# Storing the rows of every 512 KB weight unit interleaved by 16 in device memory

## The chip, the cores and the metric

The kernel runs on all 8 cores of one Trainium2 chip. The metric is the device time of one execution in microseconds, that of the slowest core; before the change it is 442.87 us, the median of three runs (442.77 to 443.36).

## What is computed

One layer of a hybrid decoder on 512 positions of width 2048, in float32. A single input projection feeds an attention branch (16 query heads, 4 key heads, window 128, a sink per head) and a gated linear recurrence (RG-LRU); both are gated, projected back, merged, projected once more and normed.

```
proj = x @ w_in
q, k, v, g_attn, x_rnn, g_rnn, m_attn, m_rnn = jnp.split(proj, SPLIT_POINTS, axis=-1)
attn = sliding_window_attention(q, k, v, sinks, rel_bias)
y_attn = (attn * jax.nn.silu(g_attn)) @ w_attn_out
h = rg_lru(causal_depthwise_conv(x_rnn, conv_w, conv_b), w_r, b_r, w_i, b_i, lru_lambda)
y_rnn = (h * jax.nn.silu(g_rnn)) @ w_rnn_out
mixed = jax.nn.sigmoid(m_attn) * y_attn + jax.nn.sigmoid(m_rnn) * y_rnn
out = mixed @ w_out
return layer_norm(DEEPNORM_ALPHA * x + out, ln_g, ln_b)
```

## The kernel before

The sequence is dealt out: each core owns 64 of the 512 positions (`OWN`). The recurrence needs all positions up to its own, so each core computes `x_rnn` for the whole prefix, with x and the weights split into a high and a low part and three matmuls for each product (lines 964 to 966, weights in `wx_hi` and `wx_lo`). Everything else is computed for the 64 own positions only: there the 64 columns of x are the stationary operand and the weights stream through TensorE (line 1018, `own_unit`). Nothing passes between cores; every core reads all the weights from its own copy in device memory.

All large inputs are cut into units of 128 rows by 1024 floats, 512 KB, each of which lies in one piece in device memory. There are 256: 3 of x with the first weights (`first_units`), 7 of x (`x_units`), 8 of the key and value weights (`kv_units`), 30 of the recurrence's input weights (`wx_units`) and 208 of the other weights (`own_units`). A unit lands in one slot of the ring `raw` of 18 slots; late in the program, once the prefix of x is no longer needed, 16 more slots are laid over it (`raw_more`).

`STREAM` is the list of units in the order of their loads, worked out at build time from the order of the steps, `STEPS`. SyncE goes through it: for each unit it waits until the slot is free (`slot_free`), mostly for a count of finished items from TensorE (`items_done`), and issues the load (line 403). Row p of the unit goes to partition p. A few small loads lie between: the recurrence's gate weights (`gate_raw`, 128 KB each, lines 406 and 409), constants and masks. The bias rows of the attention and the norm's parameters go by GpSimd's queue. The last steps of the program, `("T", 4)` to `("T", 7)`, are the final projection: 32 units of `out`, then statistics, norm and the stores (line 412).

On the host, `kernel()` arranges the inputs: `k_units` and the lines behind it cut the matrices into units, as arrays of the shape units by 128 by 1024.

Of the kernel before, what the change touches and what calls it, by code (L numbers as in the profile page):

```python
# [12 lines left out]
P = 128  # L13
# [19 lines left out]
AT_K = HEADS * HD // P  # L33
RING = 18
RUN = 16
REPEATS = OWN // RUN - 1 + RUN
LASTING = 3 * P + 8 * KT + CORES
PASSING = KEYS + PAIRS + HEADS
# [32 lines left out]
for step in STEPS:  # L71
    c, j = step
# [48 lines left out]
def wx_number(t, h):  # L121

    return t + 7 if t < 2 else 2 * t + h + 5
# [7 lines left out]
def x_number(k):  # L133

    return k + 1 if k < UK else k // UK + 2
# [22 lines left out]
for item in STREAM:  # L158
    free.sort(key=lambda f: f[:2])
    _, slot, before = free.pop(0)  # L160
# [13 lines left out]
def hybrid_layer(nc, first_units, x_units, kv_units, wx_units, own_units, gate_units, lasting, passing, one_hot,  # L174
                 ln, out):
    with ExitStack() as ctx:
# [5 lines left out]

        bias_rows_d = nc.dram_tensor("bias_rows", [HEADS, REPEATS, SPAN], F32, kind="Internal").ap()

# [130 lines left out]
        def raw_of(item):  # L315
            slot = SLOT[AT[item]]
            return raw[:, slot, :] if slot < RING else raw_more[:, slot - RING, :]

        def landed_sem(item):
            return raw_landed[SLOT[AT[item]]]  # L320
# [39 lines left out]

        @block.sync
        def _(sp_eng):
            def slot_free(s):

                before = BEFORE_IT[s]
                if before is None:
                    return
                kind, a, b = before
                if kind == "x":
                    sp_eng.wait_ge(x_lo_ready, x_number(UK * a + 1))  # L370
                elif kind == "first":
                    sp_eng.wait_ge(wx_lo_ready, 2 * a + 2)
                elif kind == "wx":
                    sp_eng.wait_ge(wx_lo_ready, wx_number(a, b))
                elif kind == "kv":
                    sp_eng.wait_ge(items_done, DONE["keys", a, 0])
                elif kind == "prefix":
                    if a % HK < HK - 1:
                        sp_eng.wait_ge(prefix_used, a - a // HK + 1)
                    else:  # L380
                        sp_eng.wait_ge(items_done, DONE["rec", KT - 1, a // HK])
                else:
                    sp_eng.wait_ge(items_done, DONE[before])

            for s, item in enumerate(STREAM):
                kind, a, b = item
                if kind == "x":
                    src = x_units[a]
                elif kind == "first":
                    src = first_units[a]  # L390
                elif kind == "kv":
                    src = kv_units[a]
                elif kind == "wx":
                    src = wx_units[2 * a + b]
                else:
                    src = own_units[OWN_UNITS.index(item)]
                if item == ("x", 6, 0):
                    sp_eng.dma_start(lasting_sb[:, 2 * P:LASTING], lasting).then_inc(lasting_landed, 16)
                if item == ("kv", 1, 0):
                    sp_eng.dma_start(passing_sb[:, :], passing).then_inc(passing_landed, 16)  # L400
                    sp_eng.dma_start(one_hot_sb, one_hot).then_inc(passing_landed, 16)
                slot_free(s)
                sp_eng.dma_start(raw_of(item), src).then_inc(landed_sem(item), 16)  # L403
                if kind == "kv" and a in (0, XU // 2):
                    t = int(a > 0)
                    sp_eng.dma_start(gate_raw[:, t, :], gate_units[t]).then_inc(gate_landed[t], 16)
                if kind == "wx" and b == 1 and a >= 2:
                    sp_eng.wait_ge(gate_lo_ready, a - 1)
                    sp_eng.dma_start(gate_raw[:, a % 2, :], gate_units[a]).then_inc(gate_landed[a % 2], 16)
            for p in range(2):  # L410
                sp_eng.wait_ge(normed, p + 1)
                sp_eng.dma_start(out[:, p, :], z[:, p, :]).then_inc(stored, 16)
            sp_eng.wait_ge(stored, 32)

        @block.gpsimd
        def _(pool):
            pool.wait_ge(rows_copied, 1)
            pool.dma_start(bias_rows_d, bias_rows.unsqueeze(1).broadcast_to([HEADS, REPEATS, SPAN])).then_inc(rows_stored, 16)
            pool.wait_ge(rows_stored, 16)

            for half in range(2):
                for a in range(OWN // RUN):
                    rows = OWN * half + RUN * a
                    pool.dma_start(probs[rows:rows + RUN, :, :],
                                   bass.AP(tensor=bias_rows_d.tensor,
                                           offset=half * PAIRS * REPEATS * SPAN + OWN - 1 + a * (SPAN - RUN),
                                           ap=[[SPAN - 1, RUN], [REPEATS * SPAN, PAIRS], [1, KEYS]])).then_inc(bias_landed, 16)

# [857 lines left out]
```

## Time and profile before

| | |
|---|---|
| median of three runs | 442.87 us |
| span of the profiled execution, slowest core | 441.6 us |
| spans of the eight cores | 439.4 to 441.6 us |
| TensorE matmul busy | 426.5 us, 97% |
| VectorE, ScalarE busy | 206.9 us, 202.2 us |
| moved by the DMA engines of the core | 139.59 MB, mean 316 GB/s |

The profile is of one execution. Its span is 1.3 us shorter than the median time of the runs, which holds what lies around the first and the last instruction. Busy TensorE means that a matmul was under way; matmuls overlap, so their mean length is longer than the pitch at which they follow each other. The time of a DMA is told twice: the issue on SyncE's queue, which can itself be held up, and the time from issue until the last of the 16 DMA engines has landed its part.

### The profile page before, as it was taken

Reading aid. Unit: us, or ns where it says so; the run is one execution under the profiler, and the core shown is the slowest. Engines: PE = TensorE matmul, PEld = TensorE weight load, DVE = VectorE, ACT = ScalarE, POOL = GpSimd, SP = SyncE. Lnnn points to the kernel's source line nnn. Section 1 sums busy time; section 2 is a strip of 40 time slices with the busy share of each in tenths; the row PEclk is TensorE's granted clock in tenths of the full one; section 3 lists DMA queues with packets and bytes.
Section 4 is the critical chain, followed back from the end, with each engine's and each line's share of the span. In section 5 each row is a group of like instructions: output and inputs, shape, how many; then the busy total and the mean of one; then the engine's idle time right before and its main releaser. Section 6 shows DMA issues by size and latency. Waiting matters only on the chain.

```text
span 441.6 us, 5047 instructions; the slowest of 8 cores (439.4 to 441.6 us)
## 1 busy us (share of the span) xinstructions
PE 426.5 (97%) x1916; PEld 240.4 (54%) x1916; DVE 206.9 (47%) x325; ACT 202.2 (46%) x262; POOL 7.2 (2%) x17
## 2 busy tenths in 40 slices
PE   7899999999999999999999999999999999999983
PEld 4585455566656555655656565656565655543320
DVE  3747634745836361535453444525252525552003
ACT  3635357653644454464544445435345445661000
POOL 0000030000000001000000000000000000000000
PEclk9999999999999999999999999999999999999997
DMA  7999999999999999999999999999999999999981
GB/s 211 331 326 336 334 277 343 334 340 330 309 332 344 332 310 292 346 336 334 341 311 341 325 342 306 341 342 324 327 319 315 315 322 317 329 344 336 329 270 52
DMA packets 40611, 139.59 MB, mean 316 GB/s; under 512 B 4635, under 2 KB 7100, under 8 KB 40588
## 3 DMA queue, kind: packets, MB, share of 16 engines
q1 hardware_dynamic: 39788, 137.14, 94.6%
q0 software_dynamic: 800, 2.15, 1.8%
q8 instruction: 15, 0.25, 0.3%
q14 instruction: 8, 0.07, 0.0%
HBM read 138.43 MB, written 0.84 MB: 315 GB/s over the span
## 4 chain that ended last, share of the span: by engine, by line
PE 85%; DMA 7%; DVE 3%; ACT 2%; SPq 1%; issue 1%; DVEq 0%; ACTq 0%
PE own_bank L1018 32%; PE xr_bank L964 14%; PE xr_bank L965 12%; PE xr_bank L966 12%; DMA raw<-own_units 4%; PE misc L1018 4%; DMA raw<-x_units 3%; PE own_bank L999 2%; PE gate_bank L1030 2%; PE gate_bank L1031 2%; PE gate_bank L1029 2%; SPq L403 1%; PE misc L990 1%; PE misc L992 1%; PE misc L991 1%
## 5 line engine op out<-in xcount | busy, mean ns | idle before, releaser
L1018 PE MATMUL own_bank<-raw,x_own 128*64 128x512 f32 x512 | 115.4, 596 | 0.0
L964 PE MATMUL xr_bank<-xt,wx_hi 128*128 128x512 f32 x239 | 96.8, 405 | 3.4 <-DVE xt L643 2.1
L965 PE MATMUL xr_bank<-xt,wx_hi 128*128 128x512 f32 x239 | 93.5, 391 | 0.0
L966 PE MATMUL xr_bank<-xt,wx_lo 128*128 128x512 f32 x239 | 93.2, 390 | 0.0
L1018 PEld LDWEIGHTS own_bank<-raw,x_own 128*64 128x64 f32 x512 | 34.8, 137 | 66.9 <-issue 66.9
L964 PEld LDWEIGHTS xr_bank<-xt,wx_hi 128*128 128x128 f32 x239 | 44.8, 187 | 34.3 <-issue 20.1
L663 DVE SCALAR_TENSOR_TENSOR xc<-xr_bank,lasting_sb,xc 128x511 f32<-128x511 f32 (+2 forms) x45 | 33.7, 748 | 47.5 <-ACT xc L478 46.4
L655 DVE TENSOR_TENSOR wx_lo<-raw,wx_hi 128x1024 fp32r<-128x1024 f32 x29 | 35.4, 1222 | 36.5 <-ACT wx_hi L470 36.4
L966 PEld LDWEIGHTS xr_bank<-xt,wx_lo 128*128 128x128 f32 x239 | 44.9, 188 | 9.9
L965 PEld LDWEIGHTS xr_bank<-xt,wx_hi 128*128 128x128 f32 x239 | 44.9, 188 | 8.4
L478 ACT ACTIVATE xc<-xr_bank,lasting_sb 128x512 f32<-128x512 f32 x15 | 11.7, 778 | 73.1 <-PE xr_bank L966 73.1
L677 DVE TENSOR_TENSOR drive<-drive,xc 128x512 f32<-128x512 f32 x15 | 10.4, 693 | 65.5 <-ACT drive L499 65.5
L497 ACT ACT_TABLE_LOAD x16 | 20.5, 1283 | 28.5 <-DVE norm L697 28.5
L497 ACT ACTIVATE rec<-gate_bank,lasting_sb 128x512 f32<-128x512 f32 x16 | 11.0, 690 | 47.6 <-PE gate_bank L1031 47.6
L470 ACT ACTIVATE wx_hi<-raw 128x1024 fp32r<-128x1024 f32 x29 | 30.3, 1044 | 0.3 <-DMA raw<-wx_units 0.2
L1018 PE MATMUL misc<-raw,h_own 128*64 128x512 f32 x124 | 27.8, 595 | 0.8 <-DVE h_own L704 0.8
L508 ACT ACT_TABLE_LOAD x16 | 20.5, 1283 | 0.3
L512 ACT ACT_TABLE_LOAD x16 | 20.5, 1283 | 0.3
L697 DVE TENSOR_TENSOR_SCAN norm<-rec,drive 128x512 f32<-128x512 f32 x16 | 19.6, 1225 | 1.7
L1018 PE MATMUL own_bank<-raw,mixed_t 128*64 128x512 f32 x68 | 16.3, 600 | 2.0 <-DMA raw<-own_units 1.8
L1018 PEld LDWEIGHTS misc<-raw,h_own 128*64 128x64 f32 x124 | 8.5, 137 | 17.5 <-issue 15.9
L462 ACT ACTIVATE kv_hi<-raw 128x1024 fp32r<-128x1024 f32 (+1 forms) x9 | 8.6, 962 | 17.4 <-DMA raw<-kv_units 11.7
(175 smaller groups left out, 415.4 us busy)
## 6 DMA issues: line engine op xcount, KB each, us to landing
raw<-own_units SPq DMA_DIRECT2D x192, 512.0 KB, 17.2
raw<-wx_units SPq DMA_DIRECT2D x30, 512.0 KB, 15.5
raw_more<-own_units SPq DMA_DIRECT2D x16, 512.0 KB, 18.6
raw<-kv_units SPq DMA_DIRECT2D x8, 512.0 KB, 17.8
raw<-x_units SPq DMA_DIRECT2D x7, 512.0 KB, 14.0
gate_raw<-gate_units SPq DMA_DIRECT2D x16, 128.0 KB, 16.5
raw<-first_units SPq DMA_DIRECT2D x3, 512.0 KB, 6.9
ln_gb<-ln POOLq DMA_DIRECT2D x4, 256.0 KB, 9.9
```

Source lines behind the costliest of these rows:

```text
L470: A(split_of(t)[0][:, h, :], raw_of(("wx", t, h)), ACT.Copy).then_inc(wx_hi_ready, 1)
L478: A(xc_of(t)[:, :], xr_bank[:, t % 2, :], ACT.Identity, scale=chan_sb[:, t, 3:4], bias=chan_sb[:, t, 4:5]).then_inc(conv_begun, 1)
L497: A(rec[:, t % NR, :], gate_bank[:, 0, :], ACT.Sigmoid, bias=chan_sb[:, t, 5:6]).then_inc(sig_r_ready, 1)
L508: A(rec[:, t % NR, :], rec[:, t % NR, :], ACT.Exp, scale=scales[:, 0, t:t + 1]).then_inc(decay_ready, 1)
L512: A(norm[:, :], norm[:, :], ACT.Sqrt).then_inc(norm_ready, 1)
L655: V.tensor_tensor(lo[:, h, :], raw_of(("wx", t, h)), hi[:, h, :], ALU.subtract).then_inc(wx_lo_ready, 1)
L663: V.scalar_tensor_tensor(xc_of(t)[:, back:S], xr_bank[:, t % 2, 0:S - back], chan_sb[:, t, 3 - back:4 - back], xc_of(t)[:, back:S], ALU.mu ...
L697: V.tensor_tensor_scan(norm[:, :], rec[:, t % NR, :], drive[:, t % NR, :], 0.0, ALU.mult, ALU.add).then_inc(scan_done, 1)
L964: mm(bank, hi, xt[:, k, 0, :], start=(k == 0), stop=False)
L965: mm(bank, hi, xt[:, k, 1, :], start=False, stop=False)
L966: return mm(bank, lo, xt[:, k, 0, :], start=False, stop=(k == KT - 1))
L1018: ins = mm(bank[rows], tokens[:, k, :], weights[:, CHUNK * n:CHUNK * n + CHUNK], start=(k == 0 and kind != "out"), stop=(k == last))
```

## The change

A unit's 128 rows stand in another order in device memory. The new order puts row p = 8a + b (a from 0 to 15, b from 0 to 7) at place 16b + a. The load undoes this: its source counts a on the outside and b inside, so that row p still goes to partition p. Neighbouring groups of 8 partitions thus read neighbouring rows of 4 KB, and the 8 rows of a group lie 64 KB apart. The destination, the size of a row, the order of the loads and all the waits stay. The loads of `gate_raw`, the constants and the masks are not touched.

On the host, `spread_rows` writes the new order:

```diff
+ROWS_TOGETHER = 16
...
+            def rows_apart(unit):
+
+                return unit.rearrange("(b a) n -> a b n", b=P // ROWS_TOGETHER)
...
-                sp_eng.dma_start(raw_of(item), src).then_inc(landed_sem(item), 16)
+                sp_eng.dma_start(raw_of(item), rows_apart(src)).then_inc(landed_sem(item), 16)
...
+    def spread_rows(units):
+
+        n, _, width = units.shape
+        return c(units.reshape(n, ROWS_TOGETHER, P // ROWS_TOGETHER, width).transpose(0, 2, 1, 3).reshape(n, P, width))
...
-    shared = {"kv_units": kv_units, "wx_units": wx_units, "own_units": own_units, "gate_units": gate_units}
+    shared = {"kv_units": spread_rows(kv_units), "wx_units": spread_rows(wx_units), "own_units": spread_rows(own_units),
+              "gate_units": gate_units}
...
-        in_maps.append({"first_units": c(np.stack(first_units)), "x_units": x_units, **shared, "lasting": c(lasting), "passing": c(passing),
+        in_maps.append({"first_units": spread_rows(np.stack(first_units)), "x_units": spread_rows(x_units), **shared, "lasting": c(lasting), "passing": c(passing),
```

## Rows read from the trace of the kernel before

**Rows 1.** The page: busy times, then the DMA engines' share in 40 slices.

```profile
PE 426.5 (97%) x1916; PEld 240.4 (54%) x1916; DVE 206.9 (47%) x325; ACT 202.2 (46%) x262; POOL 7.2 (2%) x17
...
DMA  7999999999999999999999999999999999999981
```

**Rows 2.** Spans of the cores and mean granted clock of TensorE.

```profile
core 1: 441.6 us, clock 0.993
...
core 4: 439.4 us, clock 0.991
core 5: 439.5 us, clock 0.996
...
core 7: 441.0 us, clock 0.986
```

**Rows 3.** Stretches: start:end, length, busy TensorE, clock, DMA share, GB/s.

```profile
0.00:20.00 20.00, 15.00 (x51) 1.00 0.87 265
20.00:60.00 40.00, 39.65 (x171) 1.00 1.00 329
60.00:100.00 40.00, 40.00 (x190) 1.00 1.01 326
100.00:150.00 50.00, 50.00 (x240) 1.00 1.00 328
150.00:180.00 30.00, 30.00 (x141) 1.00 1.01 308
180.00:240.00 60.00, 60.00 (x269) 1.00 1.00 336
240.00:300.00 60.00, 60.00 (x266) 1.00 1.00 331
300.00:370.00 70.00, 70.00 (x306) 1.00 0.99 319
370.00:433.00 63.00, 60.26 (x296) 1.00 0.93 310
```

**Rows 4.** Waits of the matmul queue: us in total, times, longest.

```profile
PE xr_bank L964 <- DVE xt L643: 2.1, 3, 1.0
PE own_bank L1018 <- DMA raw<-own_units: 1.8, 5, 0.7
PE xr_bank L964 <- DVE xt L633: 1.3, 1, 1.3
```

**Rows 5.** Waits of SyncE's queue, same columns.

```profile
SPq L403 <- PE own_bank L1018: 155.6, 106, 6.9
SPq L403 <- PE misc L1018: 23.7, 16, 5.6
```

**Rows 6.** Tile raw on SyncE's queue: windows 100:160, 200:280, 300:370, 393:416 in turn.

```profile
L403 SPq DMA_DIRECT2D raw<-own_units x29: 327/1042/3717, 99.3 to 158.1; - x29
...
DMA to landing us min/median/max: 15.1/17.8/21.2
...
DMA to landing us min/median/max: 12.4/15.4/19.7
...
DMA to landing us min/median/max: 8.1/11.2/15.5
...
DMA to landing us min/median/max: 17.9/19.2/21.0
```

**Rows 7.** Timeline of SyncE's queue, 368 to 392 us: start, length, loads.

```profile
370.11 3.07 SPq L403 DMA_DIRECT2D raw_more<-own_units  x5
...
374.01 15.88 SPq L403 DMA_DIRECT2D raw_more<-own_units  x11
```

**Rows 8.** Timeline of TensorE at the end: start, length, what, [idle before].

```profile
407.33 9.61 PE L1018 MATMUL own_bank<-raw_more,mixed_t 128*64 128x512 f32 x44
416.77 9.98 PE L1018 MATMUL own_bank<-raw,mixed_t 128*64 128x512 f32 x44
427.48 1.08 PE L1018 MATMUL own_bank<-raw,mixed_t 128*64 128x512 f32 x4 [0.72 <-DMA raw<-own_units]
429.13 1.08 PE L1018 MATMUL own_bank<-raw,mixed_t 128*64 128x512 f32 x4 [0.58 <-DMA raw<-own_units]
430.43 1.08 PE L1018 MATMUL own_bank<-raw,mixed_t 128*64 128x512 f32 x4 [0.22 <-DMA raw<-own_units]
431.67 1.08 PE L1018 MATMUL own_bank<-raw,mixed_t 128*64 128x512 f32 x4 [0.16 <-DMA raw<-own_units]
432.91 1.08 PE L1018 MATMUL own_bank<-raw,mixed_t 128*64 128x512 f32 x4 [0.16 <-DMA raw<-own_units]
```

**Rows 9.** The chain that ended last, at its end: start, length, what.

```profile
414.92 17.86 DMA raw<-own_units
```

**Rows 10.** DMA engines from 425 to 433 us, in 40 slices of 0.2 us.

```profile
DMA  9987989599795955332242111000000100000000
GB/s 348 348 307 266 348 307 369 246 389 389 287 328 225 328 225 225 143 123 102 123 164 102 41 82 41 41 20 41 20 20 20 41 20 20 41 20 20 0 0 0
```

**Rows 11.** Timeline of GpSimd's queue.

```profile
165.35 2.08 POOL L433 DMA_DIRECT2D ln_gb<-ln  x4 [106.21 <-DVE attn_t L765]
```

## Prediction

> **What bounds the kernel now.** I read the page first. TensorE is busy 97% of the span and the 16 DMA engines show nines in all but the first and last slices [rows 1], so two resources are nearly full and the question is which of them sets the end. All eight cores do the same within 2.2 us, at a granted clock of 0.986 to 0.996, so no core and no die is apart [rows 2].
>
> Then the stretches [rows 3]. From 60 to 370 us TensorE is busy in every microsecond, at full clock, while the queue moves 308 to 336 GB/s. The waits agree: in the whole execution the matmul queue waits 1.8 us for a unit of weights, in five places, and 3.4 us (2.1 + 1.3) for a split piece of x at the start [rows 4]. SyncE, on the other side, waits 155.6 + 23.7 us for TensorE to free a slot before it may issue the next load [rows 5]. So in the middle the stream is a little ahead of TensorE.
>
> How far it is ahead shows in the time from issue to landing. A unit lands 17.8 us after its issue between 100 and 160 us, 15.4 us between 200 and 280, and 11.2 us between 300 and 370 (medians) [rows 6]. One unit passes every 1.6 us or so (256 units of 512 KB in the 428 us between 5 and 433 us are 1.67 us each), so the queue ahead of a new unit shrinks from some eleven units to seven.
>
> The end is different. Sixteen further slots are issued from 370 us on, and the time to landing is back at 19.2 us [rows 6, 7]. TensorE works without a gap until about 426 us, and then its last five groups of four matmuls start 1.65, 1.30, 1.24 and 1.24 us apart, each just after a DMA [rows 8]. The last load is issued at 414.92 us and landed 17.86 us later, and that piece is the last large one in the chain [rows 9]. Behind it stand 8.7 us of statistics, norm and stores that the change doesn't touch. The last microseconds are those of few DMA engines: from about 430 us on, the queue moves 20 to 41 GB/s in slices of 0.2 us, one or two rows of 4 KB each [rows 10]. A unit gives each engine 8 rows, and 1.24 us for 8 rows is 155 ns a row, or 26 GB/s: one late engine, running alone, ends the kernel.
>
> **The change, part by part.** It removes and adds no instruction, no byte and no wait, and no instruction changes its place. The 256 loads of 512 KB keep their size, their 4 KB rows and their slots; two things are different.
>
> (1) Which address each row is read from. So far the 8 rows of a group of partitions lie in one run of 32 KB; now they lie 64 KB apart, and the 16 groups read 16 neighbouring rows of 4 KB at a time. If the memory serves that faster, the stream gains; if it serves it worse, it loses. The trace holds no load of this form, so I bound it by what the stream shows. Upwards: the best long stretch is 336 GB/s, the nine stretches up to 433 us lie between 265 and 336 [rows 3]; from the 331 GB/s of 240 to 300 us to 336 is 1.5%. Downwards: 308 GB/s, in the stretch in which GpSimd's queue loads the norm's parameters [rows 11], is 6% under 328 [rows 3]. Below nothing, then, and above nothing too.
>
> What a gain is worth: a gain made while the ring's queue is still at its longest is lost again as SyncE waits for slots. The queue begins to shrink at some 180 us [rows 6]; from there to 433 us are 253 us. 1.5% of these are 3.8 us. But TensorE stands behind it. Eleven units that follow without a gap start 9.44 us apart in all (407.33 to 416.77 us), 0.858 us each [rows 8]. Packed so, the group at 416.77 would be followed by the first of the last five units at 426.2 us and by the last one at 426.2 + 4 x 0.858 = 429.6 us, in place of 432.91. The cap at the end is 3.3 us. At the start TensorE idles 5.0 us of the first 20, waiting for x in pieces [rows 3]; 1.5% of 20 us is 0.3 us, and nothing after it absorbs that, since TensorE is packed from there. At most it is the 3.4 us of waits for x [rows 4], of which a faster stream can't take more than a third: those loads run at an issue pitch and with vector work between, so 1.2 us is my upper bound.
>
> (2) The form of the source, which now counts 16 by 8 by 1024 where it was 128 by 1024. SyncE may need longer to issue it. An issue takes 0.33 us at best and 1.0 us in the median between 100 and 160 us, where the queue itself holds it up [rows 6]. If each took 0.3 us more, 256 of them would be 77 us of SyncE's time, and SyncE has 179 us of waits for slots to put them in [rows 5]. What isn't covered is the first load and the last, at 0 to 0.6 us together; I take 0.2. Without that cover (were SyncE's issue to reach the 1.6 us of a unit) it would become the bound, and nothing in the rows is near it.
>
> The sum: 441.6 - 3.3 - 0.3 + 0.2 = 438.2 us of span. The median of the runs is 442.87, 1.3 us above this span; I keep that difference. **Forecast: 442.87 - 3.4, about 439.5 us.** I choose the gain, not zero, because the 16 runs that a core reads side by side become one dense one, which can hardly be harder to serve; no row here shows such a mechanism, so its chance stays under one half.
>
> **The rivals.** First, *the rate doesn't move* (442.9 us, 442.0 to 443.8). The memory may not care in which order rows of 4 KB are read, when every one is read whole and all the engines are always busy. For it: from 20 to 150 us the rate is 326 to 329 GB/s in three stretches that load different tensors [rows 3]. Against: 331 to 336 GB/s later show that something moves it. [...]
>
> Second, *the engines get in each other's way at the destination* (slower, 490 us or so). The split of a load over 16 engines could follow the form of the source: with 16 outer counts each engine would take 8 neighbouring partitions. [...] For it: the change does alter the form, on all 256 loads. Against: nothing in the trace shows how partitions are dealt to engines. [...]
>
> Third, *the reads themselves get slower*: each engine now always reads at the same place within 64 KB, and if that place belongs to one part of the memory, the late engine gets later. Each 1% of rate costs 1% of 428 us, 4.3 us, because the tail has no slack; 2 to 3% give 451 to 456 us. Against: all engines spread over the 16 places.
>
> **How the numbers follow.** Faster by the better reads 0.42 (438.0 to 441.9; 442.87 with 3.3 and 1.2 us taken off is 438.4, and 0.4 more is left for the scatter of the cores). Unchanged 0.23. Slower reads 0.15, to 456 us. Ways in shared 0.20, from 456 up to 640, with its middle at 490. To leave out no more than 2 in 10 the range goes from 438 to 475 us, which leaves some 0.14 of the last case above it and a little below. A measurement tells a difference from 0.2% (0.9 us) on. From the same cases: faster 0.42, within 0.2% 0.23, slower 0.35.
>
> **What would show it.** Faster: the stretches from 20 to 300 us at or above 336 GB/s, the time to landing between 300 and 370 us under 11 us, and the last five units 0.86 us apart without waits. Unchanged: the same table within 1%. Shared ways in: under 300 GB/s everywhere, TensorE idle on its own loads from the first stretch, landing times of 20 us and more, and the last units further apart than 1.24 us. Slower issues: a least issue time above 0.33 us. I am wrong in the step on the cap if the stream is faster and the end still waits for one late engine.

## The result and the profile after

The changed kernel takes 561.02 us (median of five runs, 547.24 to 572.62) against 443.36 us of the kernel before in the same runs: a ratio of 1.2422, with a 95% interval of 1.2363 to 1.2481. This ratio and those below count fast runs only, which here are the two of 547.24 and 555.00 us, as the other three lie over 1.5% above the fastest; the two medians would give 1.27. The kernel is a quarter slower, where I had forecast 0.8% faster.

First the cores of the profiled execution after the change, with their spans and granted clocks, which answer to [rows 2].

```profile
core 0: 503.3 us, clock 0.981
...
core 3: 544.9 us, clock 0.924
...
core 5: 537.5 us, clock 0.927
core 6: 489.9 us, clock 0.986
core 7: 545.5 us, clock 0.970
```

No core is spared, but they no longer agree: 489.9 to 545.5 us, where they lay within 2.2 us before. Whatever slows them takes a different course on each. The page of the slowest core, with its busy times, the DMA share and the rate in 40 slices, answers to [rows 1].

```profile
PE 458.2 (84%) x1916; PEld 239.8 (44%) x1916; DVE 208.1 (38%) x325; ACT 204.9 (38%) x262; POOL 7.2 (1%) x17
...
DMA  8999999999999999999999999999999999999993
GB/s 191 241 243 240 260 221 231 246 248 251 255 260 260 262 264 245 265 252 251 250 253 252 255 257 261 258 259 259 270 268 281 299 283 294 294 293 291 292 282 100
```

The DMA engines are as busy as before, and as many packets pass, but they move 241 GB/s at first and some 292 at the end, in place of 308 to 336 in the long stretches of [rows 3]. On this core the rate rises slowly over half a millisecond, which no feature of the program explains: the units are alike. Core 6, the quickest, begins at 238 GB/s as well and reaches 359. The stretches show the same, with the columns of [rows 3] (stretch, its length, busy TensorE, clock, DMA share, GB/s).

```profile
20.00:60.00 40.00, 34.22 (x139) 0.96 1.04 240
60.00:100.00 40.00, 33.09 (x125) 0.91 1.05 238
100.00:150.00 50.00, 45.42 (x217) 1.00 1.04 251
...
300.00:370.00 70.00, 62.11 (x249) 0.95 1.04 258
370.00:433.00 63.00, 57.35 (x245) 1.00 1.04 275
433.00:535.00 102.00, 77.74 (x342) 1.00 1.03 289
```

TensorE, packed before from 60 us on, now idles 6.9 us of 40 between 60 and 100 us, and in three of the stretches shown its granted clock is 0.91 to 0.96. It isn't lower wherever TensorE idles: from 433 to 535 us it idles 24 of 102 us at 1.00. It now waits for the stream in every stretch. Its waits, the queue's landing times between 100 and 160 us, and one piece of the end answer to [rows 4], [rows 6] and [rows 8]. The waits of the matmul queue after the change (us in total, times, longest):

```profile
PE own_bank L1023 <- DMA raw<-own_units: 49.5, 59, 3.2
PE own_bank L1023 <- DMA raw_more<-own_units: 10.7, 15, 0.7
```

The loads into raw between 100 and 160 us after the change (length of the issue, least, median and most; then issue to landing):

```profile
L408 SPq DMA_DIRECT2D raw<-own_units x25: 585/1804/4733, 98.7 to 157.0; - x25
...
DMA to landing us min/median/max: 22.7/24.0/26.5
```

TensorE at the end of the changed kernel (start, length, what, idle time before):

```profile
526.25 1.08 PE L1023 MATMUL own_bank<-raw,mixed_t 128*64 128x512 f32 x4 [0.78 <-DMA raw<-own_units]
528.11 1.08 PE L1023 MATMUL own_bank<-raw,mixed_t 128*64 128x512 f32 x4 [0.78 <-DMA raw<-own_units]
529.97 1.08 PE L1023 MATMUL own_bank<-raw,mixed_t 128*64 128x512 f32 x4 [0.78 <-DMA raw<-own_units]
```

These are 60 us of waits for units, landing times of 24.0 us in place of 17.8, and units that arrive 1.86 us apart at the end, where even one late engine alone had brought one each 1.24 us. On this core these are the signs that the prediction had written down for its second rival; "under 300 GB/s everywhere" doesn't hold on core 6. The least issue also grew, from 0.33 to 0.58 us.

### The profile page after: what moved, and what is told of

Its sections match the earlier page's. It is cut to its first block, busy times and chain, and to the rows that moved or that the text cites. A ratio compares the mean times of both kernels' runs of the same rounds, so it can differ in the third digit from the quotient of the medians.

```text
span 545.5 us, 5047 instructions; the slowest of 8 cores (489.9 to 545.5 us)
## 1 busy us (share of the span) xinstructions
PE 458.2 (84%) x1916; PEld 239.8 (44%) x1916; DVE 208.1 (38%) x325; ACT 204.9 (38%) x262; POOL 7.2 (1%) x17
## 4 chain that ended last, share of the span: by engine, by line
DMA 78%; PE 12%; SPq 7%; DVE 1%; ACT 1%; issue 1%; DVEq 0%
DMA raw<-own_units 62%; DMA raw<-wx_units 7%; SPq L408 7%; DMA raw<-kv_units 5%; DMA raw_more<-own_units 4%; PE own_bank L1023 4%; PE misc L1023 2%; PE xr_bank L969 2%; PE xr_bank L970 1%; PE xr_bank L971 1%; PE own_bank L1013 0%; PE own_bank L1004 0%; PE gate_bank L1034 0%; PE gate_bank L1035 0%; PE gate_bank L1036 0%
## 5 line engine op out<-in xcount | busy, mean ns | idle before, releaser
L1023 PE MATMUL own_bank<-raw,x_own 128*64 128x512 f32 x512 | 128.2, 620 | 33.7 <-DMA raw<-own_units 33.5
L969 PE MATMUL xr_bank<-xt,wx_hi 128*128 128x512 f32 x239 | 99.2, 415 | 6.1 <-DVE xt L648 6.1
L970 PE MATMUL xr_bank<-xt,wx_hi 128*128 128x512 f32 x239 | 94.9, 397 | 0.0
L971 PE MATMUL xr_bank<-xt,wx_lo 128*128 128x512 f32 x239 | 94.7, 396 | 0.0
L1023 PEld LDWEIGHTS own_bank<-raw,x_own 128*64 128x64 f32 x512 | 30.9, 137 | 115.3 <-DMA raw<-own_units 72.8
L969 PEld LDWEIGHTS xr_bank<-xt,wx_hi 128*128 128x128 f32 x239 | 46.2, 193 | 40.0 <-issue 23.2
L970 PEld LDWEIGHTS xr_bank<-xt,wx_hi 128*128 128x128 f32 x239 | 46.4, 194 | 8.8
L1023 PE MATMUL misc<-raw,h_own 128*64 128x512 f32 x124 | 29.2, 600 | 4.2 <-DMA raw<-own_units 3.5
L1023 PE MATMUL own_bank<-raw,mixed_t 128*64 128x512 f32 x68 | 18.3, 610 | 11.5 <-DMA raw<-own_units 11.4
L1023 PE MATMUL own_bank<-raw_more,mixed_t 128*64 128x512 f32 x60 | 16.2, 610 | 10.7 <-DMA raw_more<-own_units 10.7
L828 DVE BATCH_NORM_STATS2 stats<-own_bank 128x6 f32<-128x512 f32 x2 | 1.4, 699 | 55.2 <-PE own_bank L1023 55.2
L1023 PE MATMUL own_bank<-raw,attn_t 128*64 128x512 f32 x64 | 17.2, 656 | 4.7 <-DMA raw<-own_units 4.7
```

What stands on the lines that cost most here:

```text
L969: mm(bank, hi, xt[:, k, 0, :], start=(k == 0), stop=False)
L970: mm(bank, hi, xt[:, k, 1, :], start=False, stop=False)
L971: return mm(bank, lo, xt[:, k, 0, :], start=False, stop=(k == KT - 1))
L1023: ins = mm(bank[rows], tokens[:, k, :], weights[:, CHUNK * n:CHUNK * n + CHUNK], start=(k == 0 and kind != "out"), stop=(k == last))
```

## Experiments

The theories: **A**, the second rival, the loss arises at the destination, where two engines get in each other's way (the expectations say that they share a "way in", a word of the theory's own: the traces show rates and busy shares, and no ways); **B**, the memory serves the interleaved reads badly; and later **C** and **D** on what a smaller loss comes from.

**Streams without the layer.** Two kernels, one on a single core and one on all eight, run nine streams one after the other, with nothing to compute. Their loads differ in the form of the source, in its layout and in the partitions they write. The lines that matter, shortened:

```
sp.dma_start(raw[:, s, :], units[i])                                            # plain; pitched has its rows 64 KB apart
sp.dma_start(raw[:, s, :], padded[i][:, 0:8 * UNIT].rearrange("a (b n) -> a b n", b=8))
sp.dma_start(raw[:, s, :], narrow[i].rearrange("(b a) n -> a b n", b=8))        # the change
sp.dma_start(raw[:, s, :], wide[i].rearrange("(b a) n -> a b n", b=4))
sp.dma_start(raw[0:64, s, :], half of units[i])                                 # and the same to raw[32:96]
sp.dma_start(raw[32:96, s, :], half of quarters[i].rearrange("(b a) n -> a b n", b=4))
```

> Nothing of the layer is computed; one core alone runs nine streams of 22 MB (44 loads of 512 KB, or 88 of 256 KB), up to 16 in flight, each stream drained before the next, the output being whatever lies in the slots. In order: units in the plain form (128 rows); padded (counts 16 by 8, the groups of 8 rows 256 bytes apart, memory otherwise as before the change); narrow (the changed kernel's form and layout); wide (counts 32 by 4, rows interleaved by 32); pitched (plain form, rows 64 KB apart); halves to partitions 0 to 63; the same halves to partitions 32 to 95; halves to 32 to 95 with rows interleaved by 16; units in the plain form again. Theory A, two engines share a way into the destination when each has 8 neighbouring partitions: padded and narrow both slow even for one core, 1.8 to 2.5 us a unit against 1.24 plain; halves to 0 to 63 slow (only half of the ways in, 2.4 us per 512 KB), the same halves to 32 to 95 near 1.3. Theory B, the memory serves the interleaved reads badly: padded 1.24 as plain, narrow slow, pitched perhaps slow, both kinds of halves alike.

> The same nine streams on all eight cores at once; nothing of the layer is computed. Theory A: plain 1.55 us a unit (338 GB/s, as in the kernel before), padded and narrow alike at 1.8 to 2.5, wide like plain if the split over engines keeps groups of 4 partitions and like narrow if not, pitched like plain, halves to 0 to 63 at 2.4 us per 512 KB, halves to 32 to 95 at 1.55. Theory B: padded 1.55, narrow 2.0 or more, wide 2.0 or more, both kinds of halves 1.55 in plain form, and the interleaved halves to 32 to 95 slower than the plain ones.

A stretch out of each stream on the single core, in the order of the expectation, the last column being GB/s and the one before it the share of the 16 DMA engines that is busy:

```profile
10.00:50.00 40.00, 1.00 1.03 411
70.00:110.00 40.00, 1.00 1.03 247
170.00:210.00 40.00, 1.00 1.03 232
270.00:310.00 40.00, 1.00 1.03 410
330.00:370.00 40.00, 1.00 1.03 410
390.00:430.00 40.00, 1.00 1.03 205
500.00:540.00 40.00, 1.00 1.02 405
570.00:610.00 40.00, 1.00 1.03 411
630.00:670.00 40.00, 1.00 1.03 410
```

The rates fall into two classes. Plain, wide, pitched and both streams to partitions 32 to 95 run at 405 to 411 GB/s; padded, whose memory is read in the plain order, and narrow are at 247 and 232. Halves to partitions 0 to 63 run at 205 GB/s and the same halves, in the same form and from the same addresses, to partitions 32 to 95 at 405: only the place where the data arrive differs, and the factor is two. With all eight cores running, the same table reads 333, 244, 233, 326, 331, 208, 325, 323 and 331 GB/s on the slowest core. The first class falls with the number of cores (411 and 333), so there something that the cores share limits it; the second hardly does (247 and 244, 205 and 208). So what limits it isn't what the cores share. Theory B falls for the large loss. How partitions 0 to 63 come to half the rate of 32 to 95 isn't shown. The pitched stream shows that 64 KB between the rows cost nothing (410 against 411).

**The form alone, in the full kernel.** The groups of 8 rows stand in the plain order, with 256 bytes behind each, which keeps the form 16 by 8 by 1024.

```diff
-                return unit.rearrange("(b a) n -> a b n", b=P // ROWS_TOGETHER)
+                return unit[:, 0:UNIT * P // ROWS_TOGETHER].rearrange("a (b n) -> a b n", b=P // ROWS_TOGETHER)
```

> The full kernel with the changed form of the source (16 by 8 by 1024) but the rows in memory as before the change: each group of 8 rows lies in one run of 32 KB, followed by 256 bytes of padding, so that the form is kept. Theory A (the form decides which partitions an engine writes, and pairs share a way in): 540 to 575 us, as the whole change. Theory B (the interleaved reads are slow): 443 us, up to 1 us more for the longer issues.

550.71 us (525.49 to 555.42) beside 445.01 for the kernel before. The loss comes back, within the scatter, though the rows of each group lie one behind the other as before. The page of this run shows the same slow rise, here to 315 GB/s:

```profile
GB/s 187 235 236 231 233 248 197 244 242 249 250 265 263 263 261 263 261 270 264 268 268 262 263 266 287 290 306 304 325 309 288 299 293 316 317 314 315 315 315 81
```

Both kernels beside each other on one chip:

> The form 16 by 8 by 1024 with the rows in memory in plain order, again, now timed beside the changed kernel on one chip: 535 to 565 us, ratio 1.2 to 1.27. If the interleaved reads add their 1.5 to 2.5% here too, it is that much faster than the changed kernel.

> The changed kernel once more, beside form_alone_again: 545 to 575 us, ratio 1.236 to 1.248 as before; 1.5 to 2.5% over form_alone_again if the interleaved reads add to the form, the same if the form leaves them no part.

563.66 us for the form alone and 562.22 for the changed kernel, beside 449.69 for the kernel before on that chip, which was slower as a whole. Both scatter by 35 us from run to run, and the fastest of each, 536.88 and 544.79 us, are 1.5% apart. So whether the interleaved reads add their 1.5% to 2.5% here stays open; the form makes up nearly all of the loss in either case. The page of form_alone_again shows besides that the rate on a core doesn't only rise:

```profile
GB/s 201 255 256 249 265 218 227 246 249 250 249 244 246 243 244 242 250 266 256 255 265 285 304 300 308 352 323 314 266 265 264 269 269 273 275 275 275 275 274 92
```

It reaches 352 GB/s and falls back to 265. Another core of the same execution, core 4, moves 317 GB/s or more in nearly all slices from about 90 us on and ends after 456.5 us, where the slowest takes 535.1.

**When loads of this form are slow, and when they recover.** I narrowed theory A to a guess: two engines, a pair, hold each other up only while they work through their rows at the same time, which is here called "in step". From the halves (205 and 405 GB/s) and this guess two things follow: loads of 8 by 8 rows should be slow to partitions 0 to 63 and quick to 32 to 95, and slow only as long as nothing sets the engines apart. A small load sent ahead, which gives rows to 4 engines only, should do that.

```
small load: spare[0:16] <- 16 rows.rearrange("(b a) n -> a b n", b=4)
stream:     raw[0:64, s, :] <- 64 rows.rearrange("(b a) n -> a b n", b=8)
```

> Nothing of the layer is computed; one core alone runs streams of 22 MB. Five of them are 88 loads of 256 KB, 64 rows each, whose source counts 8 by 8, so that 8 engines take 8 neighbouring partitions each: first to partitions 0 to 63, then the same to partitions 32 to 95, then to 0 to 63 three times more, each time behind a small load that gives rows to 4 engines only: 4 rows each, 8 rows each, 2 rows each. Last the two streams of 44 units, narrow and padded, in the other order than before. [...] Narrow and padded keep 2.26 and 2.09. Theory B (eight neighbouring partitions are slow for an engine as such): all five streams the same, above 2 us.

I expected 2.1 to 2.5 us a load into 0 to 63 and 1.24 to 1.3 into 32 to 95; behind the small load near 1.3 with 4 rows for each of its engines, 2.1 to 2.5 with 8 and some 1.7 with 2. The first stream took 191.2 us for 88 loads (0.73 to 191.91 us), 2.17 us a load, and the one to 32 to 95 took 113.7 us, 1.29 us a load. The streams behind a small load of 4, 8 and 2 rows took 1.37, 1.31 and 1.44 us a load. Two of these three were not as expected: behind 8 rows it should have been slow, behind 2 rows slower. I had reckoned in rows alone; but the issue of the first load comes 0.71 us after the small one, and 8 rows at 155 ns take 1.24 us, so that the engines behind it would be 0.5 us late, not in step. This reckoning is an estimate, made after the result, and doesn't fit the other two: 4 rows take 0.62 us and 2 rows 0.31 us, both less than 0.71, so that nothing would be late, and yet these streams became quick. They did so by degrees. Behind 4 rows the stream moved 145 GB/s in its first 20 us and then 209; behind 2 rows 160 GB/s, then 186 to 193 for the next 80 us, and then 210. How a small load makes the stream quick is therefore not shown, only that it does. The last two streams, narrow and padded in the other order than before, took 2.29 and 2.27 us a unit, where padded and then narrow had taken 2.17 and 2.33: both are slow in either place, and the small difference between them doesn't belong to the interleaved rows alone. Since the slow stream was also the first, I alternated them.

> Nothing of the layer is computed; one core alone runs streams of 88 loads of 256 KB with the source counted 8 by 8 (8 engines, 8 neighbouring partitions each), in this order: to partitions 32 to 95; to 0 to 63; to 0 to 63 behind a small load that gives 4 rows to each of engines 0 to 3; to 0 to 63; behind the small load again; to 0 to 63; to 32 to 95; last 44 units in the changed form (narrow). Theory in step: each stream to 0 to 63 that begins with all engines at once takes 2.1 to 2.2 us per 256 KB in its first 100 us, wherever it stands; each one behind the small load, which leaves the pairs apart, 1.3 to 1.4; to 32 to 95 1.29. Theory place in the run: only the first stream to 0 to 63 is slow, the later ones near 1.3 whatever stands ahead.

SyncE's timeline of that run (start, length, which load and how many), with line 58 to partitions 32 to 95, line 52 to 0 to 63, line 65 to 0 to 63 behind the small load:

```profile
0.73 99.13 SPq L58 DMA_DIRECT2D raw<-units  x88
114.64 158.45 SPq L52 DMA_DIRECT2D raw<-units  x88
297.24 0.67 SPq L46 DMA_DIRECT2D spare<-units  x1
297.95 103.33 SPq L65 DMA_DIRECT2D raw<-units  x88
415.80 160.43 SPq L52 DMA_DIRECT2D raw<-units  x88
599.43 0.67 SPq L46 DMA_DIRECT2D spare<-units  x1
600.15 103.49 SPq L65 DMA_DIRECT2D raw<-units  x88
718.08 167.48 SPq L52 DMA_DIRECT2D raw<-units  x88
909.23 99.89 SPq L58 DMA_DIRECT2D raw<-units  x88
```

From start to start the three streams to 0 to 63 that begin together take 182.6, 183.6 and 191.2 us; the two behind the small load 118.6 and 118.7 us, and the two to 32 to 95 take 113.9 and 114.2. Same form, same partitions: 16 rows sent ahead undo the loss, each time. Stretches out of the middle of a stream begun together and of one behind the small load (stretch, length, clock, busy share of the 16 DMA engines, GB/s):

```profile
130.00:200.00 70.00, 1.00 0.51 128
320.00:390.00 70.00, 1.00 0.51 210
```

The other two streams of line 52 run at 125 and 122 GB/s and all the others at 210; the busy share is 0.51 or 0.52 in every one, so 8 of the 16 engines work. The packets say the same: the page counts 5768 under 512 B, which is 8 for each of the 616 loads counted 8 by 8, 4 for each of the two small loads, and 16 for each of the 44 units and 8 stores. So with an outer count of 4 or 8 as many engines worked on a load, and 16 with more. The times that the theory in step had forecast came true, within 0.03 us a load, in all seven streams (2.08, 2.09 and 2.17 us; 1.35 twice; 1.29 and 1.30); by the other theory the second and third stream of line 52 should have been quick. What the runs show is this: the same form into the same partitions is slow or quick by what was sent ahead of it. That engines work in pairs, which of them do, and which partitions an engine writes was my guess: the trace doesn't name the engine of a packet. Nor is it shown that the rates in the kernels, such as the fall from 352 to 265 GB/s in form_alone_again, come from the same thing. And the test of the destination was made with 64 rows; for 128 the loss is carried over from it.

**The interleaved reads, by themselves.** With a count of 32 by 4 the stream on one core was as quick as the plain one. So this form gives the change's idea without the loss at the destination, if what held for the stream (410 GB/s) holds for the kernel.

```diff
-ROWS_TOGETHER = 16
+ROWS_TOGETHER = 32
```

> The changed kernel with the rows interleaved by 32 (counts 32 by 4), so that neighbouring groups of 4 partitions read neighbouring rows. Theory A: if the split over engines deals groups of 4 partitions as for the plain form, the ways in are no longer shared, and the time is 440 to 446 us; if each engine still gets 8 neighbouring partitions, 540 to 575 us as with 16. Theory B (interleaved reads are slow): 500 us or more in either case.

457.30 us, ratio 1.0249 (1.0181 to 1.0317). Theory A's 440 to 446 us was missed by a smaller effect, which could be the form's longer issue, the order of the rows on an engine, or the reads. Three kernels tell these apart:

> The full kernel with the source counted 32 by 4, but the rows in memory in their plain order: each group of 4 rows in one run of 16 KB, then 256 bytes of padding. rows_by_32 took 457 us with the interleaved rows. If the form (its longer issues, or the order of an engine's rows) costs the 12 us, this takes 452 to 460 too; if the interleaved reads cost them, as my third rival has it, 443 to 447.

> [...] If the length of an issue costs nothing, as I had it, 443 to 446 us; if it costs what rows_by_32 lost, 452 to 460.

> The changed kernel with the rows interleaved by 32, once more, beside the two above on one chip: 452 to 460 us if its loss belongs to the kernel, near 445 if it belonged to that chip.

The form 32 by 4 over memory in plain order takes 443.34 us, ratio 1.0000 (0.9982 to 1.0017), with a least issue of 0.53 us. So the reads cost 1.5 to 2.5%, and the form 32 by 4 and its issue nothing that these runs can tell. What it looks like shows at the end of the profiled execution of rows_by_32_again. It is the longest of the four (469.77 us, where the others took 447.18 to 453.41), because of core 6 alone, with 468.0 us: the DMA engines from 447 to 460 us, in slices of 0.325 us, and TensorE beside them.

```profile
DMA  9999999743211211000000000000000000000000
GB/s 391 416 416 403 416 403 416 290 164 126 101 76 76 88 63 50 25 25 25 25 25 25 38 25 25 25 25 25 25 25 25 25 25 25 38 13 0 0 0 0
```

```profile
455.54 1.08 PE L1023 MATMUL own_bank<-raw,mixed_t 128*64 128x512 f32 x4 [0.17 <-DMA raw<-own_units]
456.79 1.08 PE L1023 MATMUL own_bank<-raw,mixed_t 128*64 128x512 f32 x4 [0.17 <-DMA raw<-own_units]
458.04 1.08 PE L1023 MATMUL own_bank<-raw,mixed_t 128*64 128x512 f32 x4 [0.17 <-DMA raw<-own_units]
```

25 GB/s for 6 us is one engine alone (from 453 to 459 us the busy share of the 16 is 0.06, one in 16), and the units that TensorE waits for come 1.25 us apart: a late engine as in [rows 10], but later. Core 4 of the same execution, which took 447.1 us and so stands for the shorter ones, ends in the same way: its last five units begin 1.27, 1.26, 1.24 and 1.25 us apart. Does the fixed place of its rows make it late?

```diff
+        shifted = np.zeros((n, P + 1, width), np.float32)
+        shifted[:, :P] = units.reshape(n, ROWS_TOGETHER, P // ROWS_TOGETHER, width).transpose(0, 2, 1, 3).reshape(n, P, width)
+        return shifted
```

> The kernel with rows interleaved by 32, and one unused row of 4 KB behind each unit in memory, so that every unit begins 4 KB further on within 64 KB. Without it (1.5 and 2.5% over the kernel before in two runs) each engine always reads at the same places within 128 KB. Theory C, an engine's fixed places belong to one part of the memory, and one such part is slow: with the places walking through all parts the loss is gone, ratio 0.998 to 1.003. Theory D, reading neighbouring rows at the same time costs something wherever they lie: the ratio stays 1.015 to 1.025.

Ratio 1.0117 (1.0074 to 1.0160), on another chip: smaller than both earlier ones, but its interval overlaps that of 1.0150, and it is clearly not the 0.998 to 1.003 of theory C, nor quite the 1.015 to 1.025 of D. It settles nothing. A part of the loss may belong to the places, but not all of it.

> Nothing of the layer is computed; all eight cores run four streams of 200 units: plain; counted 32 by 4 with the memory in plain order (grouped); counted 32 by 4 with rows interleaved by 32 (wide); the same with each unit 4 KB further on (shifted). If interleaved reads are slower in themselves, wide and shifted take 1 to 3% longer per unit than plain and grouped (1.60 to 1.65 against 1.58). If only some engine gets late and the mean rate is the same, the four are within 1% and the gap from the median engine to the last one is larger in wide. If fixed places make the late engine, shifted is like plain in both.

Core 2 of long_streams, a stretch out of each stream: plain, grouped, wide, shifted.

```profile
20.00:300.00 280.00, 1.00 1.00 335
340.00:620.00 280.00, 1.00 1.00 334
660.00:940.00 280.00, 1.00 1.00 325
990.00:1270.00 280.00, 1.00 1.00 335
```

This is the core where wide was worst: 331.5 us for its 200 units (639.57 to 971.03) against 319.8 for grouped and 320.2 for shifted. On core 0 the wide stream took 318.7 us and the others 316.1 to 318.5, no difference. The means over the eight cores are 320.7 us plain, 320.3 grouped, 323.2 wide and 319.0 shifted. So wide takes 0.8 to 0.9% longer in the mean, 12 us on core 2, and shifted, which is interleaved too, loses nothing. Interleaved reads aren't slower in themselves, then, and in this one execution theory C's forecast for shifted holds, though it failed in the kernel. At the end of the wide stream core 2 moves 48 to 58 GB/s for some 4 us, the rate of two engines (busy share 0.13 from 966 to 970 us). So these reads sometimes leave one or two engines behind; which, why, and how much their fixed places have to do with it, stays open.

**A version under the kernel before.** The plain form with an unused stretch behind each unit.

```diff
-                sp_eng.dma_start(raw_of(item), src).then_inc(landed_sem(item), 16)
+                sp_eng.dma_start(raw_of(item), src[0:P, :]).then_inc(landed_sem(item), 16)
...
+        shifted = np.zeros((n, P + 4, width), np.float32)
+        shifted[:, :P] = units
```

> The kernel before with four unused rows (16 KB) behind each unit, in the plain form. If fixed places also make the one late engine of the kernel before, its end gets earlier by up to the 3.3 us of the prediction's cap: ratio 0.993 to 0.998. If not, 0.998 to 1.002.

> The kernel before with 16 KB unused behind each unit, again, in five rounds. If the place matters to the late engine: ratio 0.995 to 0.999. If the first result was noise: 0.999 to 1.001.

> The same with 4 KB unused behind each unit. If what matters is that an engine's place changes from unit to unit: as with 16 KB. If nothing matters: 0.999 to 1.001.

16 KB: 0.9982 (0.9966 to 0.9997) and 0.9972 (0.9952 to 0.9992); 4 KB (`P + 1` in place of `P + 4`): 0.9975 (0.9958 to 0.9992). In medians that is 448.92 us against 449.69, 442.84 against 443.94 and 443.13 against 443.94. The first result fell short of its 0.993 to 0.998, into the range for no effect; the two later ones lie in the range for one. Each interval ends below 1.000, so a gain of some 0.2 to 0.3%, about 1 us, is likely real, though small; no run shows its cause. In the profiled execution of plain_shifted_again the last 27 units on the slowest core stand in two rows of TensorE's timeline, 4 matmuls to a unit:

```profile
409.73 9.61 PE L1018 MATMUL own_bank<-raw_more,mixed_t 128*64 128x512 f32 x44
419.17 13.90 PE L1018 MATMUL own_bank<-raw,mixed_t 128*64 128x512 f32 x64
```

The last five units, each of which TensorE waited for in [rows 8], now follow without a wait, to 433.07 us (419.17 and 13.90). Not on every core: core 6 of this execution still waits 1.4 us for its last units. The first row, however, begins at 409.73 us, where a group of the same size began at 407.33 in [rows 8]: here TensorE's own packed work sets the end, and it stands later. The kernel before had such a core already. These are the same units on its core 7, whose span is 441.0 us [rows 2]:

```profile
409.79 9.61 PE L1018 MATMUL own_bank<-raw_more,mixed_t 128*64 128x512 f32 x44
419.23 14.17 PE L1018 MATMUL own_bank<-raw,mixed_t 128*64 128x512 f32 x64
```

Its last group begins at 432.3 us, 0.6 us before that of the slowest core, with no wait of note for a unit in front of it.

## Why the prediction was wrong

**What bounds the kernel** was read rightly for the slowest core. The engines' stream and TensorE were both nearly full, the tail of that core had no slack, and one late engine ended it. But **the cap of 3.3 us** was mis-sized. I took it from core 1 alone, while the time is that of the slowest core: core 7, at 441.0 us, was held by TensorE's own work, so a gain at the end would have made that execution only some 0.6 us shorter (an estimate from the two spans). The 0.8 to 1.1 us of the padded units are of that size. So the forecast of 439.5 us was hardly within reach even with better reads.

**The step that failed is part (2)**, on the form of the source. I costed it as the length of an issue and found cover for that, and this much was right: the least issue grew to 0.58 us, and longer ones cost nothing that could be measured (1.0011 at 0.47 us in plain_longer_issues, 1.0000 at 0.53 us in form32_alone). But the form has a second effect, at the destination, which I left out of the sum and which has no cover at all. Form_alone shows that the form makes nearly all of the loss, and the streams to partitions 0 to 63 and 32 to 95 (205 and 405 GB/s) that such a loss arises where the data arrive. I had put it among the rivals at 0.20, on the ground that nothing in the trace shows how partitions are dealt to engines. That was true and no reason for a low chance: an unknown of such a price, on all 256 loads, should have weighed as much as the hoped-for gain, which the trace didn't show either.

**The rival's price** was too low as well. Its middle of 490 us and its end at 640 us suppose that two engines share a way in, which no run shows. The runs showed in its place 205 against 405 GB/s by the partitions alone, 2.1 to 2.3 us for a unit of the form 16 by 8 (247 and 232 GB/s on one core), and over the slowest core of the kernel 537 us for 256 units, 2.1 us each. And the range was cut at 475 us, under the rival's own middle of 490.

**The step to a gain** ("can hardly be harder to serve") failed too: rows by 32 lose 1.5 to 2.5%. My third rival had the right effect, a late engine that gets later, but its reason, an engine's fixed place, is neither borne out nor ruled out: shifted units still lost 1.2% in the kernel and nothing in the streams. Its 451 to 456 us for 2 to 3% come near the 451.53 and 457.30 us of the two runs; in the changed kernel it was hidden under the larger effect.

## What to carry to other kernels

In these streams the outermost count of the source decided how quick a load was: 128, and 32 over 4, ran at 410 GB/s on one core, and 16 over 8 at 232 to 247. So keep to the first two, and before another form is used time it in a stream by itself, with the same memory order as before. Look at every core for what sets its end before you put a price on the end of the slowest. When a change alters addresses and form at once, do the form alone first. And a small gain without a row behind it shouldn't outweigh a large loss without a row behind it.

## What the runs showed of the hardware

- The same loads of 64 rows run at 205 GB/s into partitions 0 to 63 and at 405 into 32 to 95 on one core.
- Counted 8 by 8, 88 loads of 256 KB into partitions 0 to 63 move 121 to 130 GB/s for over 150 us, while 16 rows of 4 KB sent ahead of them bring the stream to 210 GB/s within some 30 us. With 8 rows sent ahead (counted 4 by 2) it begins at 160 GB/s and takes about 100 us.
- Loads counted 8 by 8 keep 8 of the 16 DMA engines busy (busy share 0.51 or 0.52, 8 packets under 512 B for each), loads counted 16 by 8 and plain ones all 16 (1.03).
- In the kernels the slow rate comes and goes over hundreds of microseconds (on the slowest core of form_alone_again about 250 GB/s up to the middle of the span, then 352, then 265) and leaves the cores of one execution of the changed kernel 55 us apart (489.9 to 545.5 us).
- 64 KB between the rows of a load costs nothing in the plain form (410 against 411 GB/s), but with the rows interleaved by 32 the last 6 us of the loads on core 6 of rows_by_32_again were those of one engine alone, at 25 GB/s.
